# Split weights whose residual halves are written over their landing places, with three buffers for rounded halves

### Which function is being tuned?

```python
proj = jnp.einsum('bsd,dn->bsn', x, w_in[l])
fq, fk, fv, ff, mq, mk, mv, lx, lg = jnp.split(proj, IN_SPLITS, axis=-1)
log_f = jax.nn.log_sigmoid(ff + b_fgate[l])
y_fox = fox_attention(fq, fk, fv, log_f)       # 6 heads of 64
y_moba = moba_attention(mq, mk, mv)            # 6 heads of 64
h_lru = rglru_branch(lx, ...)                  # causal conv of width 4, gates, recurrence
y = jnp.concatenate([y_fox, y_moba, jax.nn.gelu(lg) * h_lru], axis=-1)
mix = headwise_rmsnorm(y, g) @ w_out[l]
x = layer_norm(ALPHA * x + mix, ln1_g, ln1_b)
hid = silu(x @ w_ffn_gate[l]) * (x @ w_ffn_up[l])
x = layer_norm(ALPHA * x + hid @ w_ffn_down[l], ln2_g, ln2_b)
```

### What was edited?

The residual half of a split weight is no longer written to a buffer of its own but over the unit's landing place (as `raw_low`, the same memory seen as fp32r). A landing place of a split weight is therefore free only after the product, not after the residual is made. The residual buffers go; the rounded halves have three buffers where they had four; the common landing places become 22 where they were 17, and the parts' memory gives 3 late places where it gave 8. ScalarE rounds K 2 to VF 3 one place later in its program, VectorE makes the residuals of K 2 to K 5 one place later, and the residual of K 0 comes after both convolutions. ScalarE's copy of the second xb block now stands before its rounding of K 0.

```diff
-    SLOTS = 4
-    RAW = 17
+    SLOTS = 3
+    RAW = 22
...
-    HOMES = (RAW, LATE_RAW, MORE_RAW, LAST_RAW, 2 * SLOTS, 1)
+    HOMES = (RAW, LATE_RAW, MORE_RAW, LAST_RAW, SLOTS, 1)
...
+    raw_low = sb(low_view, "raw_low", [P, RAW, D], F32R)
...
-    OPENS = {("K", PAIRS - 1): list(range(FIRST[1], FIRST[2])),
+    OPENS = {("K", 2): list(range(FIRST[1], FIRST[2])),
...
-        if before == ("VF", 2):
+        if before == ("K", 4):
             loads.append(first_gu)
...
+    def w_low(w):
+        u = split[w]
+        return raw_low[:, place[u[:2]], 0:u[3]]
...
-        engine.tensor_tensor(part(w_lo, w), raw_of(split[w]), f32(part(w_hi, w)), ALU.subtract)\
+        engine.tensor_tensor(w_low(w), raw_of(split[w]), f32(part(w_hi, w)), ALU.subtract)\
...
-                elif before in split_number:
-                    sp.wait_ge(*split_low_count(before))
...
         high("VM", 2)
         high("VM", 3)
         xb_copy(0)
+        xb_copy(1)
         high("K", 0)
-        xb_copy(1)
         gate(0)
         gate(1)
         high("K", 1)
-        high("K", 2)
         act.wait_ge(ff_read, 1)
         for t in range(0, ST, 2):
             v_copy(vm, t)
         gate(2)
         gate(3)
-        high("K", 3)
+        high("K", 2)
...
         conv(0)
+        conv(1)
         low("K", 0)
-        conv(1)
         low("K", 1)
-        low("K", 2)
...
-        low("K", 3)
+        low("K", 2)
...
-                last = nc.tensor.matmul(dst, part(w_lo, w)[:, at], x_hi[:, c, :], start=False, stop=c == DC - 1)
+                last = nc.tensor.matmul(dst, w_low(w)[:, at], x_hi[:, c, :], start=False, stop=c == DC - 1)
```

More of the change, by code:

```diff
@@ L118, in hymba_rows @@
     common = ctx.enter_context(ExitStack())
+    low_view = ExitStack()
+    raw_low = sb(low_view, "raw_low", [P, RAW, D], F32R)
+    low_view.close()
     raw = sb(common, "raw", [P, RAW, D])
@@ L121, in hymba_rows @@
     w_hi = sb(parts, "w_hi", [P, SLOTS, D], F32R)
-    w_lo = sb(parts, "w_lo", [P, SLOTS, D], F32R)
     parts.close()
-    raw_parts = sb(common, "raw_parts", [P, 2 * SLOTS, D])
+    raw_parts = sb(common, "raw_parts", [P, SLOTS, D])
     mixing = ExitStack()
@@ L332, in hymba_rows @@
         held_parts.append(w)
-    vf_parts = [part_place[split_number["VF", i]] for i in range(DC // 2)]
+    vf_parts = {part_place[split_number["VF", i]]: i for i in range(DC // 2)}
     after_vf = []
     for i in range(DC // 2):
-        after_vf += [FIRST[2] + i, FIRST[2] + DC // 2 + i, FIRST[4] + vf_parts[i], FIRST[4] + SLOTS + vf_parts[i]]
-    OPENS = {("K", PAIRS - 1): list(range(FIRST[1], FIRST[2])),
+        after_vf += [FIRST[2] + i, FIRST[2] + DC // 2 + i]
+        after_vf += [FIRST[4] + slot for slot, last in vf_parts.items() if last == i]
+    OPENS = {("K", 2): list(range(FIRST[1], FIRST[2])),
              ("O", 0): after_vf + list(range(FIRST[3], FIRST[4]))}
@@ L428, in load @@
                 elif slot >= FIRST[4]:
-                    sp.wait_ge(unit_used, number["VF", vf_parts.index((slot - FIRST[4]) % SLOTS)] + 1)
+                    sp.wait_ge(unit_used, number["VF", vf_parts[slot - FIRST[4]]] + 1)
                 elif slot >= FIRST[3]:
@@ L620, in _ @@
         k_high(0)
-        high("K", 4)
+        high("K", 3)
         act.wait_ge(root_arg, 1)
@@ L639, in _ @@
         pt_copy(0)
-        high("K", 5)
+        high("K", 4)
         square(0)
@@ L645, in _ @@
         nc.scalar.activation(decay[0:NFOX, :], psum[0:NFOX, B_DECAY, :], ACT.Copy).then_inc(decay_hi_done, 1)
-        high("VF", 0)
+        high("K", 5)
         pt_copy(1)
@@ L651, in _ @@
         k_high(3)
-        high("VF", 1)
+        high("VF", 0)
         pt_copy(2)
@@ L657, in _ @@
         k_high(4)
-        high("VF", 2)
+        high("VF", 1)
         square(3)
@@ L664, in _ @@
         k_high(5)
+        high("VF", 2)
+        pt_copy(4)
         high("VF", 3)
-        pt_copy(4)
         exponentials(5)
@@ L896, in _ @@
             nc.vector.tensor_tensor(y[:, t, :], xb[:, t, S - ROWS:S], gelu[:, t, :], ALU.mult).then_inc(lru_done, 1)
-        low("K", 4)
+        low("K", 3)
         mask_scores(1)
@@ L904, in _ @@
                                 ALU.subtract).then_inc(decay_lo_done, 1)
-        low("K", 5)
+        low("K", 4)
         mask_scores(2)
@@ L909, in _ @@
         k_low(3)
+        low("K", 5)
         norm(0)
@@ L1026, in product @@
                         ins = nc.tensor.matmul(psum[:, B_V + t, 0:VMCOLS], x[:, c, t * P:(t + 1) * P],
-                                               part(w_part, w)[:, j * VMCOLS:(j + 1) * VMCOLS], start=first and c == 0,
+                                               w_part[:, j * VMCOLS:(j + 1) * VMCOLS], start=first and c == 0,
                                                stop=last_one and c == DC - 1)
@@ L1031, in first_values @@
             pe.wait_ge(w_hi_done, w + 1)
-            product(x_hi, w_hi, True, False)
+            product(x_hi, part(w_hi, w), True, False)
             pe.wait_ge(x_lo_done, i + 1)
-            product(x_lo, w_hi, False, False)
+            product(x_lo, part(w_hi, w), False, False)
             ready("VM", i)
-            product(x_hi, w_lo, False, True).then_inc(unit_used, 1)
+            product(x_hi, w_low(w), False, True).then_inc(unit_used, 1)
         def keys(p, cs=range(DC)):
@@ L1062, in values @@
                     nc.tensor.matmul(dst, x_hi[:, c, rows], part(w_hi, w)[:, at], start=c == 0, stop=False)
-                    nc.tensor.matmul(dst, x_hi[:, c, rows], part(w_lo, w)[:, at], start=False, stop=False)
+                    nc.tensor.matmul(dst, x_hi[:, c, rows], w_low(w)[:, at], start=False, stop=False)
                     last = nc.tensor.matmul(dst, x_lo[:, c, rows], part(w_hi, w)[:, at], start=False, stop=c == DC - 1)
```

### Where does the old version spend its time?

The page is one execution under the profiler, slowest core; times in us unless marked ns, Lnnn a source line. Parts: engine busy times, 40 slices in busy tenths (PEclk is TensorE's granted clock), DMA queues, the critical chain, the costliest instruction groups (busy, mean ns, idle before and its releaser), DMA issues.

```text
span 197.5 us, 2818 instructions; the slowest of 8 cores (196.4 to 197.5 us)
## 1 busy us (share of the span) xinstructions
PE 187.0 (95%) x1117; PEld 134.6 (68%) x1117; DVE 79.4 (40%) x167; ACT 61.2 (31%) x109; POOL 15.8 (8%) x25
## 2 busy tenths in 40 slices
PE   6999999999979999999999999999999999999960
PEld 6997888974458888887999855877646455564410
DVE  0568894067878773552720122711010101000134
ACT  2547423249885355253421113300000000000121
POOL 7700000000000023312300000000000000000000
PEclk9999999999999999999999999999999999999998
DMA  5999999999999699922759999999999999999801
GB/s 173 249 319 291 341 336 330 352 316 303 306 298 325 220 255 294 323 85 73 247 170 256 309 300 362 329 337 340 330 355 300 324 323 331 278 382 315 306 0 53
DMA packets 16349, 55.02 MB, mean 278 GB/s; under 512 B 2000, under 2 KB 2256, under 8 KB 16336
## 3 DMA queue, kind: packets, MB, share of 16 engines
q1 hardware_dynamic: 16336, 54.84, 86.1%
HBM read 54.57 MB, written 0.26 MB: 278 GB/s over the span
## 4 chain that ended last, share of the span: by engine, by line
PE 68%; DMA 16%; DVE 4%; ACT 4%; SPq 3%; issue 3%; DVEq 0%
PE psum L1259 20%; PE psum L1077 13%; DMA raw<-in_w_k 9%; DMA raw<-in_w_lx 6%; PE psum L1001 5%; PE psum L1003 4%; PE psum L1002 4%; PE psum L1133 3%; SPq L449 3%; PE psum L1064 3%; PE psum L1063 3%; PE psum L1062 3%; PE psum L1011 2%; PE psum L1268 2%; ACT w_hi L530 2%
## 5 line engine op out<-in xcount | busy, mean ns | idle before, releaser
L1001 PE MATMUL psum<-x_hi,w_hi 128*128 128x512 f32 x64 | 26.8, 418 | 0.4 <-DVE w_lo L390 0.4
L1002 PE MATMUL psum<-x_lo,w_hi 128*128 128x512 f32 x64 | 25.3, 395 | 0.0
L1003 PE MATMUL psum<-x_hi,w_lo 128*128 128x512 f32 x64 | 25.3, 395 | 0.0
L695 ACT ACTIVATE silu<-psum 128x256 f32<-128x256 f32 (+1 forms) x6 | 2.2, 367 | 56.0 <-PE psum L1268 56.0
L1259 PE MATMUL psum<-raw,x_t 128*64 128x256 f32 x168 | 19.5, 381 | 0.0
L530 ACT ACTIVATE w_hi<-raw 128x1024 fp32r<-128x1024 f32 (+2 forms) x16 | 15.2, 952 | 9.8 <-DMA raw<-in_w_k 5.7
L390 DVE TENSOR_TENSOR w_lo<-raw,w_hi 128x1024 fp32r<-128x1024 f32 (+1 forms) x12 | 13.6, 1138 | 11.4 <-ACT w_hi L530 11.3
L1062 PE MATMUL psum<-w_hi,x_hi 128*128 128x384 f32 (+1 forms) x48 | 16.7, 349 | 0.0
L1259 PEld LDWEIGHTS psum<-raw,x_t 128*64 128x64 f32 x168 | 12.3, 137 | 6.5 <-issue 1.6
L1064 PE MATMUL psum<-w_hi,x_lo 128*128 128x384 f32 (+1 forms) x48 | 16.3, 339 | 0.0
L1063 PE MATMUL psum<-w_lo,x_hi 128*128 128x384 f32 (+1 forms) x48 | 16.3, 339 | 0.0
(11 more groups left out here) (170 smaller groups left out, 274.2 us busy)
## 6 DMA issues: line engine op xcount, KB each, us to landing
raw<-in_w_gu SPq DMA_DIRECT2D x21, 512.0 KB, 17.0
raw<-in_w_qg SPq DMA_DIRECT2D x8, 512.0 KB, 17.1
raw<-in_w_o SPq DMA_DIRECT2D x8, 512.0 KB, 8.2
raw_late<-in_w_gu SPq DMA_DIRECT2D x7, 512.0 KB, 10.2
raw_more<-in_w_dn SPq DMA_DIRECT2D x7, 512.0 KB, 17.4
raw<-in_w_k SPq DMA_DIRECT2D x6, 512.0 KB, 17.9
raw_parts<-in_w_dn SPq DMA_DIRECT2D x6, 512.0 KB, 16.3
raw_last<-in_w_gu SPq DMA_DIRECT2D x6, 512.0 KB, 15.5
```

Source lines behind the costliest of these rows:

```text
L1001: nc.tensor.matmul(dst, part(w_hi, w)[:, at], x_hi[:, c, :], start=c == 0, stop=False)
L1002: nc.tensor.matmul(dst, part(w_hi, w)[:, at], x_lo[:, c, :], start=False, stop=False)
L1003: last = nc.tensor.matmul(dst, part(w_lo, w)[:, at], x_hi[:, c, :], start=False, stop=c == DC - 1)
```

### How fast was the old version?

| what | value |
|---|---|
| timed, median of 3 | 200.62 us (200.5 to 200.66) |
| the profiled execution, its own time | 199.26 us |
| span of its slowest core (core 4) | 197.5 us |
| spans of cores 0 to 7 | 197.0, 196.8, 197.4, 196.7, 197.5, 196.6, 196.4, 196.8 us |
| granted TensorE clock, mean of cores 0 to 7 | 0.988, 0.988, 0.995, 0.995, 0.996, 0.996, 0.993, 0.988 |
| TensorE (PE) busy | 187.0 us, 95% |
| VectorE (DVE), ScalarE (ACT), GpSimd (POOL) busy | 79.4, 61.2, 15.8 us |
| TensorE waits for ScalarE's qg copy (L1184), cores 0 to 7 | none, none, 0.7, 0.4, 1.2, none, 0.6, none us |

### What was predicted before the run?

TensorE was taken as the bound, busy 187.0 of 197.5 us. The 1.0 us gate wait takes core 0 from 197.0 to 198.0 us, 0.5 us above today's slowest; transfers cancel. Forecast 201.1 us, range 200.4 to 201.8.

### What happened to the run time?

Slower: a run takes 3.2% more time than it did.

The changed kernel is slower: 1.0321 times the kernel before, 95% interval 1.0277 to 1.0365, with 207.14, 207.87 and 208.07 us against 200.5 to 200.66 us. Now and then an execution of any of these kernels has one die at a lower clock and takes 10 us or more longer; such executions are left out of every ratio and of every time given here.

The account below looks back on a forecast made before the run.

Parts of the forecast that it names:

- More landing places can only help where TensorE waits before 57 us.: Before 57 us: core 4's one long TensorE wait is 1.2 us; the feed-forward part lists no wait for a weight.
- Fewer places freed early and more in all roughly cancel for the transfers.: Weight transfers: fewer landing places freed early and more places in all were claimed to roughly cancel; no size given.
- A wait of 1.0 us at the gate products: Before the gates: VM 3's rounding waits for LX 0's product, convolutions end at 33.5 us, TensorE waits 1.0 us.
- The wait of up to 1.2 us for the qg copy goes: Copy of q and gate rows: v copies and sigmoids run some 2 us earlier, giving core 4 back 1.2 us.
- The two together cost 0.5 us: Core 4 nets 0.2 us less; cores 0, 1, 5, 7 only pay; core 0 reaches 198.0 us, 0.5 above today's slowest.
- The way to faster: Feed-forward part: timed runs starve for weights, unlike the profiled one; earlier transfers mend that, 200.1 us; faster had chance 0.16.
- All later residuals are still ready before their products.: Later residuals, each moved one place back, were claimed to be ready before their products, so no wait from them.

### Why was the prediction wrong?

The kernel was forecast at 201.1 us, range 200.4 to 201.8, and took 207.1 to 208.1 us, 3.2% over the kernel before. The main cause is that SyncE, which issues all loads in a fixed order, now stands waiting at the four landing places of the VF weights, one product after the other, until 114 us, with the loads for free late places in line behind it; with this order mended the kernel took 1.0011 times the kernel before, where it took 1.0321 times. The forecast named the direction for a reason that is a small part of the loss, so that it came out slower was in the main luck.

- **"More landing places can only help where TensorE waits before 57 us."** This looked only at what the change could give. That no wait for a weight was listed in the feed-forward part meant that the transfers were just early enough there, not that they could be late for free: in the kernel before they ran at a share of 1.0 up to 185 us and its last matmul ended at 190.8 us. A kernel with so little room is bound by TensorE and by the transfers.
- **"Fewer places freed early and more in all roughly cancel for the transfers."** This is the step that failed. It held up to 98 us, where the changed kernel was even 1.2 MB ahead. But the number of places was compared, and not the order in which SyncE asks for them. The program hands out all late places after the last VF place. Before, the VF places came free at their residuals (the last at 98.8 us), ahead of the VF products; since the residual is written into the place, they come free only at those products. Four loads, one for each product, then stand in line before all loads for late places, until 114.4 us. With that order mended (the loads behind each VF place take the late places that the same product frees), and all else of the change kept, the time fell from 1.0321 to 1.0011 times the kernel before: 3.1% of the 3.2%. The transfers of the slowest core moved 3.6 MB less from 98 to 129 us than those of the slowest core before, and TensorE then waited for weights in the feed-forward part, 2.0 to 5.1 us on each core, where it had waited for none. Giving the VF places back late is not free by itself: with that one line changed in the kernel before it took 1.0723 times its time, and with the late places in order as well still 1.0410 times. The changed kernel makes up for this part, most likely by its five more common places and the earlier issue of the first GU weight; this half of "cancel" held.
- **A wait of 1.0 us at the gate products, since the rounding of VM 3 has to wait for the product of LX 0.** Right in mechanism: 0.8 us on every core. The rounding now starts at 24.31 us on the slowest core, after 3.75 us of waiting, its residual ends at 26.17 us, the first convolution starts at 29.13 us, and TensorE stands for 0.84 us before the gates at 34.91 us.
- **The wait of up to 1.2 us for the qg copy goes, since ScalarE no longer stands behind K 2.** Right: the copy now waits for TensorE, 1.81 us on core 1, and no core waits for it. The vm copies, which stood behind K 2's landing at 41.41 us and ran at 43.86 us, now run at 42.26 us.
- **The two together cost 0.5 us, because half the cores only pay.** Not contradicted: with the late places in order and all else of the change kept, the kernel takes 0.11% more, 0.2 us (interval -0.04 to 0.27%, and 0.5 us is 0.25%). With the residual of VM 3 moved behind the lambda chain as well, the wait at the gates is gone and the kernel takes 0.34% less than the kernel before. With that residual moved and the old order of places it still took 2.6% more (interval 1.7 to 3.5%), so this wait is not what starts the loss.
- **The way to faster: the timed runs starve for weights, and earlier transfers mend that, with 200.1 us.** Not borne out: with the places in order the transfers were ahead up to 98 us (253 to 261 GB/s from 57 to 98 us on the eight cores, 227 to 248 before) and about level by 129 us on most cores, and the time was that of the kernel before within 0.3%.
- **"All later residuals are still ready before their products."** Right: after the gates TensorE waits for no rounded or residual half on any core.

What is not settled: why three of the eight cores (201.0 to 201.5 us) escape the 2 us wait for the GU weight that the other five have (they moved more in the thin stretch from 98 to 129 us, 199 to 203 GB/s against 165 to 192, but why they did is open), and how the 6.7 us divide between waits (3.7 us listed on core 1), lower clock (at most 1.7 us) and matmul groups torn apart.

### What carries over to other kernels?

Where one engine issues all loads in a fixed order, count not the free buffers but the wait that each load stands behind: a buffer that is freed later blocks every load after it, whatever they wait for. When the release of a buffer moves, reorder the list by the new times of release. And where the transfers of a stage run at a share near 1, the absence of waits for data does not mean that they have slack; work out how many bytes must have landed when the stage begins.

### What was not expected of the hardware?

VectorE and GpSimd slowed each other when both subtracted. On core 1 after, VectorE's residual of K 5, which usually takes 1.22 us, took 2.79 us, as GpSimd's residual of VF 0 had begun 0.13 us earlier. The two timelines, VectorE and then GpSimd:

```profile
80.91 2.79 DVE L397 TENSOR_TENSOR raw_low<-raw,w_hi 128x1024 fp32r<-128x1024 f32 x1
...
80.78 1.84 POOL L397 TENSOR_TENSOR raw_low<-raw,w_hi 128x768 fp32r<-128x768 f32 x1 [73.15 <-ACT w_hi L535]
```

82.62 us, when GpSimd ended, plus 1.22 us is 83.84 us; VectorE ended at 83.70 us. In the kernel before it was the other way round: VectorE began at 72.69 us and took 1.22 us, GpSimd began at 72.77 us and took 2.86 us instead of 1.84 us. The Trainium skill, "SBUF — State Buffer", section "Who interferes with whom", says that a VectorE instruction with two SBUF inputs contends with a GpSimd instruction that reads SBUF, that the shared port pair is an exclusive lock, and that the order of issue decides who is blocked. The trace agrees in both orders: the one that began later took longer by 1.57 and by 1.02 us. Neither delay reached TensorE, which was busy for all of 57 to 98 us on both cores.
